# Seven block products for each unit of the FFN up-projection

### Which function is being tuned?

```python
def conv_ffn(x, buf, w_up, conv_w, conv_b, w_down):
    T = x.shape[1]
    u = x @ w_up
    ext = jnp.concatenate([buf.astype(u.dtype), u], axis=1)
    y = conv_b + sum(conv_w[j] * ext[:, j:j + T] for j in range(CONV_W))
    val, gate = y[..., :D_FF], y[..., D_FF:]
    return (jax.nn.silu(gate) * val) @ w_down, ext[:, -(CONV_W - 1):]
```

### Which lines change?

Let A be a unit's weights as 2 x 2 blocks (value and gate columns by the two halves of the 1024 features) and B the activations as 2 x 2 blocks (halves of the features by halves of the 576 rows). Before, the unit is 8 block products of 4 x 3 matmuls. After, it is 7, M1 to M7, over sums of blocks: S1 to S4 of the weights, formed anew for each unit, and T1 to T4 of the activations, formed once for a layer. GpSimd forms S1 and S3, VectorE S2 and S4. Seven blocks of 512 weights in each partition are split into high and low parts in place of four. Running sums of the products are kept by accumulating on in a PSUM bank after ScalarE has copied its content; VectorE adds copy and bank for three of the four results, ScalarE copies the fourth. The convolution runs over one merged row of 592 (prompt, then each sequence with its two old rows), with the first tap on ScalarE and the other two on VectorE. The sums T3 and T4 lie where the residual rows are, which are stored to DRAM and loaded again. The last rows go out unit by unit. The diff, cut to its core:

```diff
--- before.py
+++ after.py
...
+        w_flat = [w[:, :, :].rearrange("p a c -> p (a c)") for w in (w_hi, w_lo)]
+        BLOCK_AT = [{"A11": (0, 0), "A12": (0, 1), "S2": (0, 2), "S1": (0, 3), "S3": (0, 4), "A22": (0, 5), "S4": (0, 6)},
+                    {"A11": (0, 7), "A12": (1, 0), "S2": (1, 1), "S1": (1, 2), "S3": (1, 3), "A22": (1, 4), "S4": (1, 5)}]
+        PAIRS_OF = {"A": ("A11", 1), "B": ("A12", 2), "C": ("S1", 2), "D": ("A22", 2)}
...
+            def block_of(l, j, v, half):
+                return (io["ffn_w_up"][l].rearrange("(h k p) c -> h p k c", h=2, p=P)[half]
+                        [:, :, bass.ds(times(j, P, v * DFF), P)])
+            def blocks_at(name, u):
+                return source(name, u).rearrange("p (k c) -> p k c", k=4)
...
+                for t in range(NTILE):
+                    n = TILES[t][1]
+                    sp.wait_ge(ln_done, 2 * l * NTILE + t + 1)
+                    sp.dma_start(kept[t * P:t * P + n, :], x_tok[0:n, t, :]).then_inc(x_kept, 16)
+                def next_blocks(j):
+                    sp.wait_ge(up_lo["A"], times(j, 1, L - 1))
+                    sp.wait_ge(up_lo["B"], times(j, 1, L - 1))
+                    sp.wait_ge(up_lo["C"], times(j, 1, L - 1))
+                    load_s_blocks(l, j)
+                    load_a_block(l, j, "A11")
+                    load_a_block(l, j, "A12")
+                    sp.wait_ge(up_lo["D"], times(j, 1, L - 1))
+                    load_d_block(l, j)
...
+                sp.wait_ge(steps, product_done(l, "M4", unit(None, NJ - 1)))
+                for t in range(NTILE):
+                    n = TILES[t][1]
+                    sp.wait_ge(x_kept, 16 * NTILE * (l + 1))
+                    sp.dma_start(x_tok[0:n, t, :], kept[t * P:t * P + n, :]).then_inc(x_again[t], 16)
...
             def ffn(l):
...
+                L = l * NJ
+                moving = {"B11": lambda part, k: (xTh, xTl)[part][:, k, 0:SPLIT],
+                          "B21": lambda part, k: (xTh, xTl)[part][:, 4 + k, 0:SPLIT],
+                          "B22": lambda part, k: (xTh, xTl)[part][:, 4 + k, SPLIT:NT],
+                          "T1": lambda part, k: (xTh, xTl)[part][:, k, SPLIT:NT],
+                          "T2": lambda part, k: x_sum2[:, part, k * SPLIT:(k + 1) * SPLIT],
+                          "T3": lambda part, k: x_sums[:, 1, part, k * SPLIT:(k + 1) * SPLIT],
+                          "T4": lambda part, k: x_sums[:, 0, part, k * SPLIT:(k + 1) * SPLIT]}
+                def product(j, bank, block, features, first=True):
+                    w = [operand_of(l, block, parity(j), part).rearrange("p (k c) -> p k c", k=4) for part in range(2)]
+                    for k in range(4):
+                        for a, b in ((0, 0), (0, 1), (1, 0)):
+                            mm = pe.matmul(ps[:, bank, 0:SPLIT], w[a][:, k, :], moving[features](b, k),
+                                           start=first and k + a + b == 0, stop=k == 3 and a == 1, skip_group_check=True)
+                    mm.then_inc(steps, 1)
...
+                def m2(j):
+                    pe.wait_ge(up_lo["B"], times(j, 1, L + 1))
+                    if not is_unit(j, 0):
+                        pe.wait_ge(c11_out, times(j, 1, L))
+                    product(j, 2, "A12", "B21")
+                def m6(j):
+                    pe.wait_ge(up_lo["B"], times(j, 1, L + 1))
+                    pe.wait_ge(copied, times(j, 3, 3 * L + 1))
+                    product(j, parity(j), "S2", "T2", False)
+                def m5(j):
+                    pe.wait_ge(up_lo["C"], times(j, 1, L + 1))
+                    if not is_unit(j, 0):
+                        pe.wait_ge(c12_out, times(j, 1, L))
+                    product(j, 3, "S1", "T1")
+                def m7(j):
+                    pe.wait_ge(copied, times(j, 3, 3 * L + 2))
+                    product(j, parity(j), "S3", "T3", False)
+                def m4(j):
+                    pe.wait_ge(up_lo["D"], times(j, 1, L + 1))
+                    pe.wait_ge(copied, times(j, 3, 3 * L + 3))
+                    product(j, parity(j), "A22", "T4", False)
+                def m3(j):
+                    pe.wait_ge(c22_out, times(j, 1, L + 1))
+                    product(j, 3, "S4", "B22", False)
...
+                def up(j, next_first=True):
+                    m2(j)
+                    m6(j)
+                    turn_tail(later(j, -1))
+                    m5(j)
+                    m7(j)
+                    if next_first:
+                        m1(later(j, 1))
+                    m4(j)
+                    m3(j)
+                parts_ready = 11 * l
+                zero, one = unit(None, 0), unit(None, 1)
+                pe.wait_ge(x_part_lo, parts_ready + 3)
+                m1(zero)
+                pe.wait_ge(x_part_lo, parts_ready + 4)
+                m2(zero)
+                after_ln(2 * l, [3])
+                m1(one)
+                after_ln(2 * l, [4])
+                pe.wait_ge(x_part_lo, parts_ready + 6)
+                m6(zero)
+                pe.wait_ge(x_part_lo, parts_ready + 7)
+                m5(zero)
+                pe.wait_ge(x_part_lo, parts_ready + 8)
+                m7(zero)
+                pe.wait_ge(x_part_lo, parts_ready + 9)
+                m4(zero)
+                pe.wait_ge(x_part_lo, parts_ready + 11)
+                m3(zero)
+                up(one)
+                with pe.Fori(1, NJ // 2 - 1) as i:
+                    up(unit(i, 0))
+                    up(unit(i, 1))
+                up(unit(None, NJ - 2))
+                up(unit(None, NJ - 1), False)
...
+                def copy_product(j, which, last):
+                    act.wait_ge(steps, product_done(l, last, j))
+                    if which < 2:
+                        reader = (c11_out, c12_out)[which]
+                    else:
+                        reader = c22_out
+                    if not is_unit(j, 0):
+                        act.wait_ge(reader, times(j, 1, L))
+                    act.activation(copies[:, which, :], ps[:, parity(j), 0:SPLIT], ACT.Copy,
+                                   scale=-1.0 if which == 2 else 1.0).then_inc(copied, 1)
...
+                def gate_start(j):
+                    act.wait_ge(steps, product_done(l, "M4", j))
+                    act.activation(ext[:, parity(j), 1, 2:2 + SPLIT], ps[:, parity(j), 0:SPLIT], ACT.Copy,
+                                   scale=-1.0).then_inc(c21_out, 1)
+                def first_tap(j, v):
+                    u = parity(j)
+                    act.wait_ge(pads_set, times(j, 1, L + 1))
+                    if v:
+                        act.wait_ge(c21_out, times(j, 1, L + 1))
+                        act.wait_ge(c22_out, times(j, 1, L + 1))
+                    else:
+                        act.wait_ge(c11_out, times(j, 1, L + 1))
+                        act.wait_ge(c12_out, times(j, 1, L + 1))
+                    if not is_unit(j, 0):
+                        act.wait_ge(gated, times(j, 1, L))
+                    act.activation(conv_y[:, v, 0:CONV], ext[:, u, v, 0:CONV], ACT.Identity, bias=fj[:, u, v, SIDE - 1:SIDE],
+                                   scale=fj[:, u, v, 2 * SEQS:2 * SEQS + 1]).then_inc(tap_first[v], 1)
...
+                def up(j, last=None, feed=3, begin=None):
+                    before = later(j, -1)
+                    copy_product(j, 0, "M1")
+                    round_blocks(l, "D", j)
+                    first_tap(before, 0)
+                    copy_product(j, 1, "M6")
+                    take_tail(before)
+                    if feed >= 1:
+                        round_blocks(l, "B", later(j, 1))
+                    else:
+                        split_hi(DOWN_FIRST[l])
+                    silu(before)
+                    copy_product(j, 2, "M7")
+                    if feed >= 1:
+                        round_blocks(l, "C", later(j, 1))
+                    if feed >= 3:
+                        round_blocks(l, "A", later(j, 2))
+                    if feed >= 1:
+                        side_of(later(j, 1))
+                    else:
+                        first_rows(TILES[0:2])
...
             def ffn(l):
...
+                L = l * NJ
+                zero, one = unit(None, 0), unit(None, 1)
+                def lo_blocks(name, j):
+                    u = parity(j)
+                    first, n = PAIRS_OF[name]
+                    dve.wait_ge(up_hi[name], times(j, 1, L + 1))
+                    if is_unit(j, 1, 2):
+                        dve.wait_ge(up_lo[name], times(j, 1, L))
+                    dve.tensor_tensor(operand_of(l, first, u, 1, n), source(first, u, n),
+                                      operand_of(l, first, u, 0, n).bitcast(F32), ALU.subtract).then_inc(up_lo[name], 1)
+                def second_sum(j):
+                    u = parity(j)
+                    dve.wait_ge(s_added[u], fills(j, 1, l))
```

(203 more changed lines are left out.)

455 lines of the change are left out of this document (273 added, 182 removed).

### What did one profiled run look like?

How to read it: one execution, slowest core, us unless ns; L and a number is a source line. 1 busy time by engine, 2 the same in 40 slices (tenths; PEclk the granted TensorE clock), 3 DMA queues, 4 the chain that set the end, 5 groups by cost and what they waited for, 6 DMA issues and landing times.

```text
span 1536.0 us, 24297 instructions
## 1 busy us (share of the span) xinstructions
PE 1471.8 (96%) x9372; PEld 1303.5 (85%) x9372; DVE 908.4 (59%) x1735; ACT 561.8 (37%) x1063; POOL 60.3 (4%) x90
## 2 busy tenths in 40 slices
PE   7999898999999999999999999999999999999995
PEld 6888666689999999878798888768999999998784
DVE  4644254486666666534731877765766666664536
ACT  3212276433333333332324433551433333343231
POOL 1012200010000000000100100110100000000000
PEclk9999999999999999999998999999999999999998
DMA  5235323733222221543322211361222222214211
GB/s 193 95 103 168 102 88 115 188 91 95 82 82 81 80 78 61 211 147 138 136 67 71 83 55 55 114 214 55 62 84 80 78 81 81 82 55 136 90 60 62
DMA packets 153912, 153.56 MB, mean 100 GB/s; under 512 B 12375, under 2 KB 123223, under 8 KB 153383
## 3 DMA queue, kind: packets, MB, share of 16 engines
q1 hardware_dynamic: 149938, 139.54, 29.9%
q0 software_dynamic: 3904, 13.07, 2.4%
HBM read 140.76 MB, written 21.91 MB: 106 GB/s over the span
## 4 chain that ended last, share of the span: by engine, by line
PE 86%; DVE 6%; ACT 3%; issue 2%; POOL 1%; DMA 1%; SPq 0%; ACTq 0%; DVEq 0%; POOLq 0%
PE ps L705 70%; PE ps L716 5%; PE ps L686 3%; PE ps L1076 2%; PE ps L780 1%; PE ps L814 1%; ACT w_hi L1223 1%; DVE x_reg L1829 1%; ACT attn_side L1209 1%; DVE w_lo L1615 1%; PE ps L997 1%; POOL w_lo L2220 1%; DVE x_reg L1811 1%; DVE ln_stats L1818 1%; DVE x_reg L1833 1%
## 5 line engine op out<-in xcount | busy, mean ns | idle before, releaser
L705 PE MATMUL ps<-xh_reg,w_hi 128*128 128x288 f32 x1552 | 462.8, 298 | 6.5 <-POOL w_lo L2220 3.5
L705 PE MATMUL ps<-xh_reg,w_lo 128*128 128x288 f32 x1552 | 458.6, 295 | 0.0
L705 PE MATMUL ps<-xl_reg,w_hi 128*128 128x288 f32 x1552 | 458.5, 295 | 0.0
L705 PE MATMUL ps<-w_hi,xh_reg 128*128 128x512 f32 x768 | 307.9, 401 | 5.2 <-DVE x_reg L1811 2.5
L705 PE MATMUL ps<-w_hi,xl_reg 128*128 128x512 f32 x768 | 301.7, 393 | 0.0
L705 PE MATMUL ps<-w_lo,xh_reg 128*128 128x512 f32 x768 | 301.6, 393 | 0.0
L705 PEld LDWEIGHTS ps<-xh_reg,w_hi 128*128 128x128 f32 x1552 | 292.8, 189 | 8.7 <-issue 6.2
L705 PEld LDWEIGHTS ps<-xl_reg,w_hi 128*128 128x128 f32 x1552 | 292.9, 189 | 0.0
L705 PEld LDWEIGHTS ps<-xh_reg,w_lo 128*128 128x128 f32 x1552 | 292.7, 189 | 0.0
L1615 DVE TENSOR_TENSOR w_lo<-raw,w_hi 128x2048 fp32r<-128x2048 f32 (+1 forms) x51 | 111.4, 2184 | 243.5 <-ACT w_hi L1223 243.5
L705 PEld LDWEIGHTS ps<-w_hi,xh_reg 128*128 128x128 f32 x768 | 145.9, 190 | 37.8 <-issue 3.3
(11 more groups left out here) (207 smaller groups left out, 1456.1 us busy)
## 6 DMA issues: line engine op xcount, KB each, us to landing
raw<-in_ffn_w_up SPq DMA_DIRECT2D x88, 512.0 KB, 5.0
raw<-in_ffn_w_down SPq DMA_DIRECT2D x40, 512.0 KB, 4.7
raw<-in_attn_w_in SPq DMA_DIRECT2D x24, 512.0 KB, 4.8
raw<-in_gla_w_in SPq DMA_DIRECT2D x24, 512.0 KB, 4.6
out_swa_s<-in_state_swa_kv SPq DMA_DIRECT2D x16, 496.0 KB, 6.4
x_reg<-in_x_prompt SPq DMA_DIRECT2D x8, 512.0 KB, 10.2
raw<-in_gla_w_out SPq DMA_DIRECT2D x8, 512.0 KB, 4.6
out_swa_p<-arena POOLq DMA_DIRECT2D x18, 128.0 KB, 3.0
```

Of the source, the lines that this page charges most:

```text
L705: mm = pe.matmul(out, lhs(i, a), rhs(i, b), start=first and i == 0 and a + b == 0, stop=last and i == ks - 1 and a == 1)
```

### How long did it take before?

| quantity | value |
|---|---|
| median of 3 runs | 1536.7 us (1535.14 to 1538.75) |
| span of the profiled execution | 1536.0 us |
| TensorE busy | 1471.8 us (96%) |
| VectorE busy | 908.4 us (59%) |
| ScalarE busy | 561.8 us (37%) |
| GpSimd busy | 60.3 us (4%) |
| share of TensorE in the chain that ended last | 86%, of it 70% of the span on the line of the three-part products |
| idle time of VectorE before the first tap, whole span | 174.3 us, ended by ScalarE's copies |

### Faster or slower?

The edit cost 3.5% of the run time.

The kernel became slower: 1591.2 us median (1586.29 to 1592.73, 4 runs) against 1535.92 us, a ratio of 1.0353 with a 95% interval of 1.0327 to 1.0379. Of the profiled spans, 1590.9 us against 1536.0, 52 of the 55 us lie between the first and the last product matmul of the two up-projections: 291.8 and 288.8 us before, 316.4 and 316.4 after (start times in the trace).

What follows compares the result with a forecast made beforehand. The prediction took TensorE alone to bound the up-projection before, with VectorE deciding how much saving arrives. A period near 11.5 us saves 57 us, layer starts return 18, leaving 39: 1498 us, range 1480 to 1523.

Steps and rivals of the forecast that it cites:

- TensorE's new rate: Up-projection: a unit of 84 matmuls and two transposes takes 11.3 us on TensorE, 1.57 us less, 69 us over 44 units.
- VectorE's own load: Up-projection unit: VectorE's operations sum to about 11.6 us by durations, some 10.7 as busy time, about TensorE's period.
- The step that failed: Up-projection unit: GpSimd's two additions of 512 cost about 2.3 us and end well ahead of use.
- The start of a layer: Layer start: T2, T3, T4 need the last row tile; 9 us of idle TensorE per layer, 18 us.
- The rival: Up-projection: GpSimd's additions and waits stretch VectorE's unit to 12.9 us, nothing saved, 1555 us; chance of slower 0.06.

### Why was the prediction wrong?

The forecast was 1498 us, 39 us faster; the kernel took 1591.2, 55 us slower. The main cause is that GpSimd's additions hold up VectorE: with each of the two additions that GpSimd makes for a unit cut to one column from the third unit on, and no instruction of the other engines changed, the same kernel took 1500.4 us, and with GpSimd's work at the start of the layers cut as well, 1487.8 us. That is 91 us and 13 us less. (A unit is 128 value and 128 gate columns of an up-projection; a layer has 22.)

- **TensorE's new rate was right.** Predicted 11.3 us for a unit of 84 matmuls and two transposes, by 0.131 us a matmul; measured 11.37 in each run in which GpSimd's steady additions were cut to one column or made fills. Against 12.94 before, that is 69 us over 44 units, which the change has to give.
- **VectorE's own load was right.** Predicted about 10.7 us of busy time in a unit; measured 10.4 with GpSimd's additions cut to one column (36.6 of 40 us). Alone, this load does not limit the kernel: TensorE was then busy for all 40 us.
- **The step that failed is GpSimd's.** The forecast priced its two additions by their own length, about 2.3 us a unit, saw that they end well ahead of use, and put their cost at nothing. Indeed nobody waits for their results. But they stretch the VectorE instruction beside them, 38 times in each up-projection and by about 1.0 us each, 2 us a unit. An addition of 512 took 1.78 us in place of 0.68. The unit went from 11.37 to a mean of 13.69 us: over 2 x 18 units 83 us, more than the 69 that the change gives. The page "SBUF — State Buffer" of the Trainium skill, section "Who interferes with whom", names the case, a VectorE instruction with two SBUF inputs beside a GpSimd instruction that reads SBUF; the measured durations agree.
- **VectorE's spare time was no reserve.** With the additions cut to one column VectorE stood idle for 1.0 us of the 11.37 us unit, but that did not absorb the 2 us: with the additions moved onto VectorE, 1.4 us more work, the unit became 1.4 us longer (12.75) and VectorE was still idle for 0.9 us of it. It is in a loop with TensorE. In the changed kernel the late gate result delays the last product of nearly every unit by 1.7 us, and VectorE then waits 0.3 us for that product and 0.4 us for the next unit's value (13 of the 16 units from 1180 to 1400 us; in the other three, with the lower clock of the next point, 1.5 to 1.6 and 0.6 to 0.7 us).
- **The clock took a little more.** In the steady part of each up-projection the clock fell to 1.2 GHz for 3.4 us four times (0.96 as the mean of a 40 us stretch), where TensorE had stood still 1.7 us in each unit; in the runs without GpSimd's steady additions it never did there. Most units have 13.4 to 13.5 us, those with a slow stretch 15.0 and the one behind each about 13.0, so about 9 of the 83 us are this.
- **The start of a layer was priced too low.** Predicted 9 us of new idle time; measured 15.0 and 17.8 us over that of the kernel before (22.3 and 22.1 us over TensorE's work, against 7.3 and 4.3). With GpSimd's work there and its steady additions cut it would be 5.6 and 8.3, below the estimate of 9 for the chain of activation sums; whether that rest is this chain, no run shows. What was left out is again GpSimd: its work at the start costs 6.2 us a layer and its first steady additions 3.3. The last unit of a layer costs 2 us more (20.1 us for 11 products, 17.9 at full rate). In all, -69 + 83 + 33 + 4 and 3 us outside the up-projections make 54 of the measured 55 us.
- **The rival named the cause and had too small a chance.** The sentence on the other side had GpSimd's additions and waits stretch VectorE's unit to 12.9 us, for 1555 us; it was 13.69 and the start 33 us in place of 18. The chance of slower was put at 0.06.

The theory that VectorE is just overfilled fell with one run: the additions moved onto VectorE, 1.4 us more work a unit, made the changed kernel 35 us faster, 1556.1 us. That is still 1.1% slower than before: a unit of 12.75 us saves little against 12.94, and the starts of the two layers still cost 29 us more than before.

The rows that the forecast used show no VectorE instruction with two SBUF operands beside a GpSimd one, but the trace of the kernel before has the case. One step of the layer norm, L1829, has two operands of 1024 columns in SBUF. All its executions (minimum, median and maximum in ns):

```profile
...
L1829 DVE SCALAR_TENSOR_TENSOR x_reg<-x_reg,ln_mv,arena x20: 1275/1284/2268, 303.9 to 1525.3; 128x1024 f32<-128x1024 f32 x16, 64x1024 f32<-64x1024 f32 x4
...
```

The timeline (start and duration in us) has the longest, beside a GpSimd subtraction of 2048 columns, one of those from whose length the forecast priced GpSimd's additions:

```profile
...
761.82 4.54 POOL L2220 TENSOR_TENSOR w_lo<-raw,w_hi 128x2048 fp32r<-128x2048 f32 x1 [129.10 <-ACT w_hi L1223]
...
765.18 2.27 DVE L1829 SCALAR_TENSOR_TENSOR x_reg<-x_reg,ln_mv,arena 128x1024 f32<-128x1024 f32 x1
...
```

Two of the 20 began while such a subtraction ran and took 2.27 and 2.26 us; the other 18 took 1.27 to 1.29.

### What carries over to other kernels?

Work that goes to GpSimd to relieve VectorE was not free here, where both read SBUF: two additions of 512, 1.3 us each alone, cost VectorE 2 us a unit and the kernel 91 us. So price a GpSimd instruction as VectorE time too wherever a VectorE instruction with two SBUF operands may lie beside it, and do not count on VectorE's idle time to take that up while it waits in turn with TensorE. In a trace, compare the longest and the shortest duration of one form, not its mean; equal instructions with durations of 0.83 and 1.87 us pointed to a neighbour here, and no list of waits named it. The trace of the kernel before can already show it. To find the price, shrink the suspect's operands to one column under the same waits, before anything is rebuilt.

### What did the runs show of the hardware?

The hold-up works both ways. VectorE's operation of 256 columns that began 0.22 us after a GpSimd subtraction of 2.39 us ended 0.28 us after it, and took 2.45 us in place of 0.42. A GpSimd addition of 512 took 1.28 to 1.33 us where no VectorE instruction with two SBUF operands was under way at its start, or one for at most 0.2 us more, and in the steady part up to 2.3 us behind one that had begun first. What was not held up: VectorE instructions with one operand in PSUM (0.459 us beside GpSimd, 0.457 alone), and instructions of two SBUF operands beside fills of GpSimd, which write SBUF and read none (0.68 and 0.83 us, as alone). The page "SBUF — State Buffer" of the Trainium skill, section "SBUF: two separate sides", describes this as an exclusive lock that the first to start keeps for its whole instruction; these durations agree.
